# Expert weights split by two engines in place of three, with a quarter of each gate and up matrix multiplied in fp32

### What is the reference?

```
for e in range(16):
    he = silu(h @ w_gate[e]) * (h @ w_up[e])        # 1024 -> 512
    out = out + combine[..., e:e+1] * (he @ w_down[e])   # 512 -> 1024
```

### What does the change do?

POOL splits nothing any more. For gate and up the tokens' last two of eight 128-row blocks (k = 6, 7; K_SPLIT = 6) are gathered in plain fp32 into `ga32` (64 columns; the two partial products now add up in PSUM) and multiplied with the weights in the `ring` slot itself (`widen_direct`). So a turn has ten split pieces, 3 + 3 + 4, all w_hi on ACT and all w_lo on DVE. A gate or up slot is free when its three pieces are split and its direct products are done (semaphore `direct`). PE's scatter is in two halves, one ahead of the transposes and one behind them with the second half of the gather. The gather copies are all ACT's from the second group on. POOL keeps the `pickT` copy.

```diff
-PER_TURN = dict(w_hi=9, w_lo=9, w_hi_p=3, w_lo_p=3, w_used=12, ...
+PER_TURN = dict(w_hi=10, w_lo=10, w_used=10, direct=2, ...
+SPLIT_BY_SLOT = (3, 3, 4)
+SPLIT_UP_TO = (3, 6, 10)
+N_SPLIT = 10
+K_SPLIT = 6
@@ SP
-                            sp_.wait_ge(sem("w_lo_p"), turns_before("w_lo_p", l, p, e) + j + 1)
-                            q.settle()
+                            if j < 2:
+                                sp_.wait_ge(sem("direct"), turns_before("direct", l, p, e) + j + 1)
+                                q.settle()
@@ PE
+                def widen_direct(p, e, j):
+
+                    for k in range(K_SPLIT, KD):
+                        ins = mm(bank[j][0:CAP, :], ga32[:, (e // GROUP) % 2, k - K_SPLIT, e % GROUP, :],
+                                 ring[:, e_slot[j], k * 512:k * 512 + 512], start=False, stop=False)
+                    ins.then_inc(sem("direct"), 1)
...
+                    widen_split(p, e, j, 0)
+                    widen_direct(p, e, j)
+                    widen_split(p, e, j, 1)
+                    widen_split(p, e, j, 2)
...
                     if e > 0:
-                        scatter(p, e - 1)
-                    if g + 1 < GROUPS:
-                        pe.wait_ge(sem("ga_ev_a"), turns_before("ga_ev_a", l, p, 0) + GROUP * (g + 1) + i + 1)
-                        gather(0, g + 1, 2 * i + 1)
+                        scatter(p, e - 1, 0)
 
                     pe.wait_ge(sem("hid"), turns_before("hid", l, p, e) + 1)
...
                     ins.then_inc(sem("hidT_mm"), 1)
+                    if e > 0:
+                        scatter(p, e - 1, 1)
+                    if g + 1 < GROUPS:
+                        pe.wait_ge(sem("ga_ev_a"), passes_before("ga_ev_a", l, p) + gathered + 1)
+                        gather(0, g + 1, 2 * i + 1)
@@ ACT, turn
-                    pieces(p, e, 1, SHARED_PIECES)
+                    pieces(p, e, 1, range(3))
                     pieces(p, e, 2, (0,))
...
                     A(gl, gl, ACT.Silu).then_inc(sem("act_gate"), 1)
+                    pieces(p, e, 2, (1,))
...
-                    pieces(p, e, 2, (1, 2))
+                    pieces(p, e, 2, (2,))
...
+                    if g + 1 < GROUPS:
+                        gathered(p, 0, g + 1, 2 * i + 1)
+                    pieces(p, e, 2, (3,))
                     if e < N_EXP - 1:
-                        pieces(p, e + 1, 0, SHARED_PIECES)
+                        pieces(p, e + 1, 0, range(3))
@@ POOL
-                    g.tensor_copy(w_hi[:, n % RP, :], src).then_inc(sem("w_hi_p"), 1)
...
-                    g.tensor_tensor(w_lo[:, n % RP, :], src, w_hi[:, n % RP, :].bitcast(F32),
-                                    ALU.subtract).then_inc(sem("w_lo_p"), 1)
@@ DVE, turn
-                    pieces(p, e, 2, (1,))
-                    if g + 1 < GROUPS:
-                        gathered(p, 0, g + 1, 2 * i + 1)
                     dve.wait_ge(sem("hidT_hi"), turns_before("hidT_hi", l, p, e) + 1)
...
-                    pieces(p, e, 2, (2,))
+                    pieces(p, e, 2, (2, 3))
```

More of the change, by code:

```diff
@@ L73, in split_piece_used @@
     return LAST_USE[SPLIT[n // 4]] if n % 4 == 3 else ("dw_used", 3 * (n // 4) + n % 4 + 1)
-PER_TURN = dict(w_hi=9, w_lo=9, w_hi_p=3, w_lo_p=3, w_used=12, ga_mm=2, ga_ev_a=1, ga_ev_v=1,
-                pickT_mm=1, pickT=1, pickT_p=1, gu_cp=2, gu_sum=2, act_gate=1, hid=1,
+PER_TURN = dict(w_hi=10, w_lo=10, w_used=10, direct=2, ga_mm=2, pickT_mm=1, pickT=1, pickT_p=1,
+                gl_cp=1, g_sum=1, act_gate=1, ul_cp=1, u_sum=1, hid=1,
                 hidT_mm=1, hidT_hi=1, hidT_lo=1, y_mm=1, y_hi=2, y_lo=2)
-PER_PASS = dict(pick=1, sc_mm=4, x_acc=4)
+PER_PASS = dict(pick=1, sc_mm=4, x_acc=4, ga_ev_a=28, ga_ev_v=4)
 CAP = 64
@@ L874, in gather, with scatter @@
                     ins.then_inc(sem("ga_mm"), 1)
-                def scatter(p, e):
+                def scatter(p, e, nh):
+                    c = slice(nh * 512, nh * 512 + 512)
+                    pe.wait_ge(sem("y_lo"), turns_before("y_lo", l, p, e) + nh + 1)
                     pe.wait_ge(sem("pickT_p"), turns_before("pickT_p", l, p, e) + 1)
[L879 to L882, removed]
-                            b = ACC[nh * 2 + tb]
-                            to = pickT[:, e % 2, tb * P:tb * P + P]
-                            mm(bank[b][:], to, y_hi[:, c], start=(e == 0), stop=False)
-                            ins = mm(bank[b][:], to, y_lo[:, c], start=False, stop=(e == N_EXP - 1))
-                            if e == N_EXP - 1:
-                                ins.then_inc(sem("sc_mm"), 1)
@@ new lines, in piece_ready, with widen_split @@
+                def piece_ready(p, e, j, i):
+                    pe.wait_ge(sem("w_lo"), turns_before("w_lo", l, p, 0) + N_SPLIT + piece_no(e, j, i) + 1)
+                def widen_split(p, e, j, i):
+                    piece_ready(p, e, j, i)
+                    at = piece_no(e, j, i) % RP
+                    for k in (2 * i, 2 * i + 1):
+                        c = slice((k % 2) * 512, (k % 2) * 512 + 512)
+                        tile = ga[:, (e // GROUP) % 2, k, e % GROUP].rearrange("p a b -> p (a b)")
+                        mm(bank[j][:], tile, w_hi[:, at, c], start=(k == 0), stop=False)
+                        ins = mm(bank[j][:], tile, w_lo[:, at, c], start=False, stop=(k == K_SPLIT - 1))
+                    ins.then_inc(sem("w_used"), 1)
@@ L968, in one_pass @@
                         turn(p, e)
-                    scatter(p, N_EXP - 1)
+                    for nh in range(2):
+                        scatter(p, N_EXP - 1, nh)
                 one_pass(0)
@@ L1266, in _ @@
                 with act.Else():
-                    for name in ("w_hi", "gu_cp", "pickT", "act_gate", "ga_ev_a", "hidT_hi", "y_hi"):
+                    for name in ("w_hi", "gl_cp", "pickT", "act_gate", "ul_cp", "ga_ev_a", "hidT_hi", "y_hi"):
                         act.wait_ge(sem(name), done_in_pass_0(name, l))
@@ L1507, in _ @@
             dve.sem_inc(sem("ffn_done"), 1)
-            dve.sem_inc(sem("w_lo"), LO_BIAS)
-            dve.sem_inc(sem("w_lo_p"), LO_P_BIAS)
+            dve.sem_inc(sem("w_lo"), N_SPLIT)
+            dve.sem_inc(sem("direct"), 2)
             dve.sem_inc(sem("w_used"), RP)
```

166 lines of the change are left out of this document (73 added, 93 removed).

### What did one profiled run look like?

The page is one execution under the profiler, slowest core; times in us unless marked ns, Lnnn a source line. Parts: engine busy times, 40 slices in busy tenths (PEclk is TensorE's granted clock), DMA queues, the critical chain, the costliest instruction groups (busy, mean ns, idle before and its releaser), DMA issues. The chain is left out here.

```text
span 1622.4 us, 18087 instructions
## 1 busy us (share of the span) xinstructions
PE 1302.4 (80%) x5124; PEld 934.1 (58%) x5124; DVE 977.4 (60%) x1261; ACT 660.9 (41%) x1005; POOL 753.3 (46%) x625
## 2 busy tenths in 40 slices
PE   4999978999487877787769998898975777777773
PEld 2874644676365655565548645466854565556552
DVE  3306365422679888888622254654127888898885
ACT  4122303322365655555430412043234655556552
POOL 5730063200656666776436202612007666766663
PEclk8999989999589999998879998999996889999987
DMA  8443213432557777878264431164144777877771
GB/s 218 132 156 104 104 52 120 152 143 104 124 209 267 275 292 272 302 281 292 103 203 131 156 105 52 52 217 146 52 169 70 266 273 290 298 278 281 289 287 60
DMA packets 58384, 299.25 MB, mean 184 GB/s; under 512 B 4016, under 2 KB 8224, under 8 KB 45728
## 3 DMA queue, kind: packets, MB, share of 16 engines
q1 hardware_dynamic: 55536, 294.07, 50.9%
q0 software_dynamic: 2736, 3.87, 2.2%
HBM read 296.88 MB, written 1.05 MB: 184 GB/s over the span
## 5 line engine op out<-in xcount | busy, mean ns | idle before, releaser
L1863 DVE TENSOR_TENSOR w_lo<-ring,w_hi 128x1024 fp32r<-128x1024 f32 x288 | 482.4, 1718 | 8.8 <-ACT w_hi L994 6.8
L994 ACT ACTIVATE w_hi<-ring 128x1024 fp32r<-128x1024 f32 x328 | 330.0, 1054 | 40.7 <-PE bank L533 26.4
L906 PE MATMUL bank<-w_hi,ga 128*128 128x512 f32 x512 | 226.1, 442 | 101.3 <-DVE w_lo L1863 83.9
L1448 POOL CAST w_hi<-ring 128x1024 fp32r<-128x1024 f32 x96 | 181.6, 1892 | 204.4 <-PE bank L949 170.9
L1451 POOL TENSOR_TENSOR w_lo<-ring,w_hi 128x1024 fp32r<-128x1024 f32 x96 | 267.7, 2789 | 17.9 <-POOL w_hi L1448 17.9
L468 PE MATMUL bank<-ring,hT 128*128 128x512 f32 (+2 forms) x576 | 217.9, 539 | 4.0 <-ACT hT L1029 2.2
L907 PE MATMUL bank<-w_lo,ga 128*128 128x512 f32 x512 | 215.3, 420 | 0.0
L906 PEld LDWEIGHTS bank<-w_hi,ga 128*128 128x128 f32 x512 | 104.4, 204 | 155.2 <-DVE w_lo L1863 109.9
L468 PEld LDWEIGHTS bank<-ring,hT 128*128 128x128 f32 x576 | 113.5, 199 | 102.0 <-issue 96.7
L948 PE MATMUL bank<-w_hi,hidT 128*128 128x512 f32 x256 | 120.1, 469 | 41.7 <-DVE hidT L1960 41.7
L462 PE MATMUL bank<-hT,ring 128*128 128x256 f32 (+1 forms) x544 | 119.3, 380 | 1.9 <-DVE hT L1569 1.9
(11 more groups left out here) (441 smaller groups left out, 2151.9 us busy)
## 6 DMA issues: line engine op xcount, KB each, us to landing
ring<-in_w_e_gate SPq DMA_DIRECT2D x32, 2048.0 KB, 8.1
ring<-in_w_e_up SPq DMA_DIRECT2D x32, 2048.0 KB, 8.2
ring<-in_w_e_down SPq DMA_DIRECT2D x32, 2048.0 KB, 8.1
ring<-in_w_in SPq DMA_DIRECT2D x24, 2048.0 KB, 8.3
ring<-in_w_ckv SPq DMA_DIRECT2D x4, 2048.0 KB, 9.6
ring<-in_w_branch SPq DMA_DIRECT2D x4, 2048.0 KB, 10.3
ring<-in_w_out SPq DMA_DIRECT2D x4, 2048.0 KB, 11.2
ring<-in_w_cq SPq DMA_DIRECT2D x2, 2048.0 KB, 14.7
```

The costliest lines, as they stand in the source:

```text
L906: mm(bank[j][:], tile, w_hi[:, n % RP, c], start=(k == 0), stop=False)
L994: return A(dst, src, ACT.Copy, **kw)
L1448: g.tensor_copy(w_hi[:, n % RP, :], src).then_inc(sem("w_hi_p"), 1)
L1863: v.tensor_tensor(w_lo[:, n % RP, :], ring[:, e_slot[j], i * PIECE:i * PIECE + PIECE], w_hi[:, n % RP, :].bitcast(F32), ALU.subtract).then ...
```

### What were the times without the change?

| | us |
|---|---|
| median of 3 runs | 1618.54 (1616.63 to 1620.39) |
| profiled execution, its time | 1624.06 |
| its span, first to last instruction | 1622.4 |
| mean granted clock of TensorE | 0.903 |

### What was expected?

DVE, its pieces slowed by POOL's help, was taken as the engine to look at. A turn of 19.1 + 0.65 = 19.75 us against 22.24 saves 2.49 us, 80 us over 32 turns: 1539 us, range 1498 to 1588.

### What happened to the run time?

Change in run time: -6.7%.

| | before | after |
|---|---|---|
| time, median of 4 runs | 1618.06 us | 1510.43 us |
| lowest and highest | 1616.63 to 1620.39 | 1506.83 to 1511.86 |
| ratio, 95% interval | | 0.933, 0.931 to 0.935 |
| span of the profiled execution | 1622.4 | 1509.3 |

What follows compares the result with a forecast made beforehand.

Steps and rivals of the forecast that it cites:

- Rival D: DVE's pieces stay at 1718 ns without POOL, slowed by ACT's and PE's reading; turn 23.4 us, 1656 us; chance 0.02.
- fp32 price: Direct products on PE: 8 instructions at 0.44 us each, +3.5 us a turn; bounds 0.227 and 0.88 each.
- chain: Work and waits across PE, ACT and DVE from `hid` to `hid`: 19.4 us, last group 18.35, mean 19.1.
- start of the transposes: PE's transposes start 0.45 us after `hid` ends.
- `pickT` collision: POOL's `pickT` copy meeting a w_lo piece costs DVE 0.45 us a turn; bounds 0 and 1.01.
- PE's way from the gate product to the end of the up product: PE takes 9.3 us from 6.7 to 16.0; ACT comes for `ul` at 16.5, slack 0.5 us.
- 0.1 us to spare: Down load lands 8.1 us after issue, at 13.65; silu follows the gate sum with 0.1 us spare.
- three signs: Would prove it wrong: ACT awaiting the down load over 1 us, DVE pieces above 1.4 us, ACT awaiting PE after up products.
- clock term: Half-clock down product after PE's 2.4 us wait for `hid`: +1.3 us in one turn of two, so +0.65; bounds 0 and 1.3.
- Rival A: PE's clock falls in every turn: 20.4 us, or 21.7 with slow fp32 products; 1560 or 1601 us; chance 0.17.
- B: Rival: chain shorter than drawn, so loads bound the turn at 17.9 us; 1480 us; chance 0.09.
- C: Rival: bunched loads take over at 7.4 us each, down load late, turn 22.5 us; 1627 us; chance 0.07.

Runs made afterwards that it cites:

- 3: Changed kernel without direct fp32 products: all 12 pieces split by ACT and DVE, GpSimd keeping only the `pickT` copy; 1565.01 us, ratio 0.967.
- 4: Changed kernel plus three casts and three tensor_tensor of 128x1024 on GpSimd, unawaited, in every turn but a layer's last; 1644.05 us, ratio 1.016.
- 10: Changed kernel with the down slot loaded in two halves, the second with its own semaphore; 1501.13 us.
- 11: Changed kernel with the down load in two halves and one direct product less in gate and in up; 1484.14 us.
- 7: Changed kernel with one direct product less in gate and in up, for timing only; 1501.52 us.
- 9: Changed kernel with ACT's fourth down piece early, whole scatter ahead of transposes, second gather behind, and down load in two halves; 1486.95 us, ratio 0.918.
- 8: Changed kernel with ACT's fourth down piece early, scatter and gathers ahead of transposes, one direct product less in gate and up; 1469.63 us.
- 1: Changed kernel with ACT splitting the fourth down piece ahead of the `hidT` copy; 1495.18 us, ratio 0.925.
- 2: Changed kernel with both scatter halves and the second gather back ahead of PE's transposes; 1496.27 us, ratio 0.925.

### Why was the prediction right, and what it mis-sized?

**What bound before** was right and is shown from both sides: without GpSimd's pieces DVE's take 1234 ns (3), with such work put back 1704 ns and the gain is gone (4). Rival D is out.

**The fp32 price** held. Four direct instructions take 1.93 us in the timeline after; forecast at 0.44 from start to start, 3 x 0.44 + 0.59 = 1.91. 64 stationary columns cost the same as 128. What it buys, about 1.7 us per turn, is the difference of 3 and the changed kernel.

**The chain** held in its links but for its end, and was 0.7 us too long. From the end of `hid`, in us, for the turn shown (one of the first three groups):

| | forecast | measured |
|---|---|---|
| transposes start | 0.45 | 0.15 |
| `hidT` lo ends | 2.1 | 1.7 |
| fourth down piece ends | 5.45 | 5.0 |
| `y_lo` ends | 10.2 | 9.6 |
| sum for gate ends | 14.8 | 13.6 |
| down load landed | 13.65 | 13.5 |
| ACT's first down piece ends | 14.7 | 14.6 |
| PE free, `ul` copy starts | 16.0, 16.5 | 16.4 |
| `hid` ends | 19.4 | 18.7 |

Three terms of the sum were mis-sized here. The start of the transposes was taken from a row of before with 0.45 us, and was 0.15. The `pickT` collision was taken at 0.45, as a share of a cast's, and cost DVE nothing: the copy starts at 602.38, beside the last 0.35 us of three pieces and the start of the sum, and these take 3.48 and 0.67 us; three pieces without it take 3.50 (at 692.27), and a sum 0.68 (at 606.93). It is the copy that pays: in every turn in which it runs beside the last 0.35 us or so of a piece it takes 0.60 to 0.63 us, and in the others 0.39 or 0.40, as here:

```profile
451.50 0.39 POOL L1477 CAST pickT<-pickT 64x256 fp32r<-64x256 f32 x1 [16.36 <-ACT cw_parts L1019]
```

By the rule of the Trainium skill (SBUF — State Buffer, Who interferes with whom) one of the two engines waits for the other. This trace agrees for the copy, which loses 0.2 us, but DVE never does here; in 4, with large instructions, DVE loses: two pieces take 2.4 us more than two alone.

The third term is PE's way from the gate product to the end of the up product, 24 x 0.227 + 8 x 0.44 + 0.3 = 9.3 us, which the prediction put off the path with 0.5 us of slack. It took 10.1 (595.92 to 606.05): 0.1 to 0.2 us go at each change between split and direct products and behind each wait, which a sum over starts leaves out. It began 0.5 us earlier than drawn. So PE ended at 16.4 and not 16.0, while ACT was there at 16.1, and the slack was gone.

So DVE's sum for gate came 1.2 us earlier than drawn, ahead of the load, which had been given 0.1 us to spare: now the load holds silu, and ACT waits 1.0 us for it. Of the three signs that the prediction had listed against itself two came, then: ACT waiting for the down load by a microsecond (1.01 here, 0.87 on average over 25 waits), and ACT waiting for PE behind the up product (0.33 here). Neither means that the load was late, as it landed as forecast (8.3 us behind its issue, forecast 8.1). The others were earlier than drawn, so that load and PE, both given slack, ended up holding the turn together (10 and 11).

**The clock term** was the other miss. It stood at 0.65 in every turn, as half of 1.3. In the first three groups it was 0 but for three turns (the first of each layer, 19.3 us, behind a wait of 2.30, and one of 19.9 behind 1.30). There the wait for `hid` was 0.87 us (1.08 a turn later) and not 2.4, because PE's last product ended 0.4 us later than drawn, `hid` came 0.7 earlier, and the transposes followed it 0.3 sooner. In the last group, which has no gather, it was there. Two turns of that group, PE's transposes and down product:

```profile
702.75 0.66 PE L954 MATMUL bank<-ident,gul 64*128 64x64 f32 x4 [1.35 <-DVE gul L1959]
...
704.75 0.39 PE L971 MATMUL bank<-w_lo,hidT 128*128 128x512 f32 x1
```

```profile
720.62 0.66 PE L954 MATMUL bank<-ident,gul 64*128 64x64 f32 x4 [1.51 <-DVE gul L1959]
...
723.86 0.63 PE L970 MATMUL bank<-w_hi,hidT 128*128 128x512 f32 x1
```

The first of these turns takes 17.87 us from `hid` to `hid`, the second 19.35. The price of the clock was right in this group, 1.3 against 1.5; it was paid in three of the six turns between the four last `hid` of each layer (19.26, 17.87, 19.35 and 17.75, 17.74, 19.34 us), one in two, as forecast for all turns. Set against their neighbours, the six slow turns cost about 0.2 us a turn over the whole stage, an estimate from these numbers, where 0.65 stood. Without them the last group's turn is 17.8, forecast 18.35.

Rival A is this mechanism, and half clock does come back in 7 and 4, where PE's waits are longer. But the length of the wait does not decide it, and so it is not shown that the short wait kept the clock up here. In 3 PE waited 2.3 us ahead of the transposes in turn after turn, and five turns on end of layer 1 ran at a granted clock of 1.00:

```profile
1312.48 0.66 PE L940 MATMUL bank<-ident,gul 64*128 64x64 f32 x4 [2.34 <-DVE gul L1942]
...
1291.95:1393.82 101.87, 84.38 (x350) 57.47 (x350) 86.73 (x91) 81.45 (x115) 9.59 (x5) 1.00 0.82 308
```

In 9, in the last group, half clock follows a wait of only 0.45 us (and one of 1.01 ahead of the down product):

```profile
673.79 0.66 PE L961 MATMUL bank<-ident,gul 64*128 64x64 f32 x4 [0.45 <-DVE gul L1965]
...
676.05 0.63 PE L976 MATMUL bank<-w_lo,hidT 128*128 128x512 f32 x1
```

**The sum.** The mean turn from `hid` to `hid` is (739.82 - 457.78) / 15 = 18.80, against 19.75: 0.95 us, times 32 = 30 us, and the time was 29 below the forecast. In the first three groups the mean turn was 18.87 (both layers) where 19.4 + 0.65 = 20.05 stood, in the last 18.55 where 18.35 + 0.65 = 19.0 stood. In the last group the chain gave 0.55 and the clock took 0.1 of it back; in the first three the chain gave about 0.6 and the clock 0.5 to 0.6. The collision and the clock lay inside the bounds that the prediction had set for them; with both at 0 its own turn was 18.7 us. PE's way to the end of the up product lay on the other side, 0.8 us too short, and a start 0.5 us earlier than drawn hid most of it.

**Rivals B and C.** C (loads at 7.4 us each) is out by 335 GB/s here and 350 GB/s in 9. Its bunching was real: a gate load takes 9.4 us to land and an up load 9.5, against 8.1 and 8.2 before; but ACT never waits for either, and the down load still takes 8.2. B's premise, a chain shorter than drawn, came true in part, and ACT waits 21.8 us in all for the down load; but its turns of 17.9 us came only in the last group. The loads are not a wall at 348 GB/s: in 8 the same loads came at 363.

**What the change itself left lying** is shown by 1, 2 and 9: scatter and gather behind the transposes were worth nothing and cost 14 us, by the gather's delay as far as 1 and 2 tell; and 23 us in all lie between the changed kernel and 9.

### What carries over to other kernels?

An engine that helps another may slow it by more than it takes over; put the helper's load alone on the chip (4), or take it away without a substitute (3), before you credit the substitute. When several engines come to the end of a turn within half a microsecond of one another, a single cure can show a third of what it gives beside the other, as 0.28 and 0.29 against 0.82 here: shorten two strands together (10 and 11) before you give one up. Slack that a forecast gives to a strand is only as good as the sum behind it: 0.5 us on PE was less than what the sum had left out. A clock term is to be set down per kind of turn, with 0 and its full price as bounds: here it was 0 in nearly all turns with a gather and 1.5 us in half of those without, and the length of the wait ahead did not tell which.

### What was not expected of the hardware?

- A plain fp32 product with 64 stationary columns costs as much as one with 128: four instructions of 512 columns in 1.93 us.
- GpSimd's `pickT` copy of 64x256 takes 1.01 us in the kernel before every time. After, it takes 0.39 us without a `w_lo` piece on DVE beside it and 0.61 with the last 0.35 us of one; DVE was not measurably slower for it. The 1.01 us may be a longer overlap of the same kind; no run shows that.
- After waits of 1.35 us ahead of the transposes the down product ran at full clock in one turn (the row at 702.75) and at half clock in another (19.26 us, its row below, behind the transposes at 683.49). With 0.45 us in 9 followed by half clock and 2.34 us in 3 by full clock, the wait's length does not tell. What does is open. The Trainium skill (TensorE: Matmul & The Clock Gate, HAM oscillation) describes a loop, with longer waits than these, in which the engine starts again at its lower clock after every wait; the rows agree that half clock comes back from turn to turn, but not after every wait of the same length.

```profile
683.49 0.66 PE L954 MATMUL bank<-ident,gul 64*128 64x64 f32 x4 [1.35 <-DVE gul L1959]
...
685.75 0.63 PE L971 MATMUL bank<-w_lo,hidT 128*128 128x512 f32 x1
```

- Two loads of 1 MB in place of one of 2 MB land in 6.9 us each at the median in 9 (6.5 in 10, 6.2 in 11), against 8.2 in the changed kernel, and with them ACT's wait for the down load is gone.
